# Third weight sum of a seven-product up-projection: from VectorE to an adding DMA on GpSimd's queue

## The edit

S3 is no longer summed by VectorE: GpSimd's DMA queue loads one part and, once it has landed, adds the other to it in SBUF. The first load of S1, which SyncE issued, goes to GpSimd's queue too. SyncE issues only A11, A12 and A22. Counts of semaphores follow. Two orders change besides: the token sums of part 3 are made in block 3 instead of block 2, and in the last step three of the hidden low parts come ahead of `take_c22`.

```diff
-    TOKEN_SUMS = {0: (), 1: (0,), 2: (1, 2, 3), 3: ()}
+    TOKEN_SUMS = {0: (), 1: (0,), 2: (1, 2), 3: (3,)}
...
-                for j in (A11, A12, S3, S1, A22):
-                    n = m + 3 if j == S1 else m + 2
-                    if n < STEPS:
-                        sp.wait_ge(S["value_or_piece_used"], product_of(m, j))
-                        load_piece(n, j)
+            for m in range(STEPS):
+                if m < 2:
+                    ready(sp, ("ub", FS - 3 + 2 * m))
+                for j in (A11, A12, A22):
+                    if m >= 2:
+                        sp.wait_ge(S["value_or_piece_used"], product_of(m - 2, j))
+                    load_piece(m, j)
...
-        def third_sum(m):
-
-            dve.wait_ge(*arrived(m, S3, 1))
-            step(dve.tensor_tensor(piece(pieceR, m, S3)[:, :, :], piece(pieceR, m, S3)[:, :, :], piece(pieceR, m, A11)[:, :, :], ALU.add), S["count_or_sum"], free=True)
...
             if more:
                 fourth_sum(m + 1)
-                third_sum(m + 1)
                 low_piece(m + 1, A11)
...
+            if not more:
+                for f in range(3):
+                    low_hidden(f)
             take_c22(m)
             if more:
                 low_piece(m + 1, S3)
                 low_piece(m + 1, S1)
             else:
-                for f in range(5):
+                for f in range(3, 5):
                     low_hidden(f)
...
             elif j == S3:
-                act.wait_ge(S["count_or_sum"], SUMS + 3 * m + 3)
+                act.wait_ge(*arrived(m, S3, 2))
...
-        def add_piece(m, j):
-
-            pool.wait_ge(*arrived(m, j, 1))
-            pool.dma_start(piece(pieceR, m, j)[:, :, :], up_piece(FS + m, int(j == S1), 0), accum_op=ALU.add).then_inc(arrived(m, j, 2)[0], 16)
-
-        for m in range(STEPS):
-            add_piece(m, S1)
+        def summed_piece(m, j, first, second):
+
+            out, done = piece(pieceR, m, j)[:, :, :], arrived(m, j, 1)
+            pool.dma_start(out, up_piece(FS + m, *first)).then_inc(done[0], 16)
+            pool.wait_ge(*done)
+            pool.dma_start(out, up_piece(FS + m, *second), accum_op=ALU.add).then_inc(done[0], 16)
+
+        ready(pool, ("ub", FS - 3))
+        summed_piece(0, S1, (1, 1), (1, 0))
+        summed_piece(0, S3, (1, 0), (0, 0))
+        ready(pool, ("ub", FS - 2))
+        summed_piece(1, S1, (1, 1), (1, 0))
+        ready(pool, ("ub", FS - 1))
+        summed_piece(1, S3, (1, 0), (0, 0))
+        summed_piece(2, S1, (1, 1), (1, 0))
+        for m in range(STEPS - 2):
+            pool.wait_ge(S["value_or_piece_used"], product_of(m, S3))
+            summed_piece(m + 2, S3, (1, 0), (0, 0))
+            if m + 3 < STEPS:
+                pool.wait_ge(S["value_or_piece_used"], product_of(m, S1))
+                summed_piece(m + 3, S1, (1, 1), (1, 0))
```

More of the change, by code:

```diff
@@ L703, in arrived @@
             return s_query_then_piece[m % 2], 16 * len(range(m % 2, NS, 3)) + 16 * (m // 2) + 16 * parts
[L704 to L707, removed]
+        at = m % 3 if j == S1 else 3 + m % 2
+        return s_value_then_piece[at], 32 * VALUE_HOMES.count(at) + 32 * (m // 3 if j == S1 else m // 2) + 16 * parts
     SUMS, TOOK = COMPARE + 1, 2 * len(COUNTED_STEPS)
@@ L714, in took @@
         return S["compare_or_take"], 2 * len(COUNTED_STEPS) + len(TAKEN) * m + TAKEN.index(what) + 1
-    TOKEN_ORDER = [("plain", 0), ("high", 0), ("plain", 1), ("plain", 2), ("plain", 3), ("high", 1), ("high", 2), ("high", 3), ("high", 4)]
+    TOKEN_ORDER = [("plain", 0), ("high", 0), ("plain", 1), ("plain", 2), ("high", 1), ("high", 2), ("plain", 3), ("high", 3), ("high", 4)]
     def tokens_at(what, p):
@@ L848, in load_piece @@
                 src = up_piece(f, 0, 1)
-            elif j == S3:
-                src = up_piece(f, 1, 0)
             else:
@@ L2258, in fourth_sum @@
         def fourth_sum(m):
-            dve.wait_ge(S["count_or_sum"], SUMS + 3 * m + 1)
+            dve.wait_ge(S["count_or_sum"], SUMS + 2 * m + 1)
             step(dve.tensor_tensor(piece(pieceR, m, S4)[:, :, :], piece(pieceR, m, S2)[:, :, :], piece(pieceR, m, A12)[:, :, :], ALU.add), S["count_or_sum"], free=True)
-        def third_sum(m):
-            dve.wait_ge(*arrived(m, S3, 1))
-            step(dve.tensor_tensor(piece(pieceR, m, S3)[:, :, :], piece(pieceR, m, S3)[:, :, :], piece(pieceR, m, A11)[:, :, :], ALU.add), S["count_or_sum"], free=True)
         def low_piece(m, j):
@@ L2344, in _ @@
                 fourth_sum(0)
-                third_sum(0)
                 for j in range(S4):
@@ L2921, in high_piece @@
             elif j == S2:
-                act.wait_ge(S["count_or_sum"], SUMS + 3 * m + 1)
+                act.wait_ge(S["count_or_sum"], SUMS + 2 * m + 1)
             elif j == A12:
@@ L2931, in high_piece @@
             else:
-                act.wait_ge(S["count_or_sum"], SUMS + 3 * m + 2)
+                act.wait_ge(S["count_or_sum"], SUMS + 2 * m + 2)
             step(act.activation(pieceH[j][:, :, :], piece(pieceR, m, j)[:, :, :], ACT.Copy), S["relu_or_high"], free=True)
```

## The computation

```python
xn2 = rms_norm(x, g_ffn)                       # 1024 channels
up = xn2 @ w_up                                # w_up: 1024 x 5632
a_up, b_up = up[..., :D_FF], up[..., D_FF:]    # D_FF = 2816
a_ext = jnp.concatenate([ffn_past.astype(a_up.dtype), a_up], axis=1)
a_c = causal_dwconv(a_ext, fcw, fcb)
x = x + (jax.nn.silu(a_c) * b_up) @ w_down
```

## Baseline

| | before |
|---|---|
| median of 3 runs | 1170.37 us (1168.33 to 1173.81) |
| profiled execution, its own time / span | 1173.81 / 1172.0 us |
| TensorE busy | 1082.4 us (92%) |
| VectorE busy | 850.5 us (73%) |
| ScalarE / GpSimd busy | 385.5 (33%) / 200.1 us (17%) |
| mean granted TensorE clock | 0.958 |
| chain that ended last | TensorE 65%, VectorE 21%, GpSimd 4% |

### One profiled run, no edit

One profiled execution on the slowest core, in us unless ns is written; L12 is line 12 of the kernel. 1 busy time (PEld: TensorE's weight loads), 2 busy tenths in 40 slices (PEclk: granted clock), 3 DMA queues, 4 the chain that ended last, 5 costly groups with the idle time before them and its releaser, 6 DMA issues.

```text
span 1172.0 us, 17107 instructions
## 1 busy us (share of the span) xinstructions
PE 1082.4 (92%) x6522; PEld 864.8 (74%) x6522; DVE 850.5 (73%) x1772; ACT 385.5 (33%) x817; POOL 200.1 (17%) x207
## 2 busy tenths in 40 slices
PE   5999999999779999997878899998999999999997
PEld 3667798665467753445454579998999999999997
DVE  5197999688789999978671164589899999863221
ACT  2111233222110134433232223335455655642221
POOL 0011210000010223317577100000110110001112
PEclk9999999999899999995698899999899999999999
DMA  9210550012324535517679223134565656223331
GB/s 314 55 72 2 187 197 1 1 72 79 138 104 173 153 97 171 193 53 245 206 222 354 81 69 108 37 94 112 125 144 146 138 140 141 84 75 94 107 96 36
DMA packets 129260, 143.96 MB, mean 123 GB/s; under 512 B 9279, under 2 KB 96218, under 8 KB 128150
## 3 DMA queue, kind: packets, MB, share of 16 engines
q1 hardware_dynamic: 101077, 81.39, 22.9%
q0 software_dynamic: 22752, 50.14, 15.3%
q10 hardware_dynamic: 5349, 11.34, 2.7%
HBM read 137.33 MB, written 5.51 MB: 122 GB/s over the span
## 4 chain that ended last, share of the span: by engine, by line
PE 65%; DVE 21%; POOL 4%; issue 4%; ACT 4%; DMA 2%; ACTq 0%; DVEq 0%; SPq 0%
PE G L1162 7%; PE G L947 7%; PE G L1452 6%; PE G L1453 6%; PE G L1454 6%; PE G L927 5%; PE G L1543 4%; PE G L1544 4%; PE G L1545 4%; POOL vsel L3092 3%; ACT late L2655 2%; DVE hT L1738 2%; DVE odd_taps L1738 2%; DVE junk L1832 2%; PE TB L1543 2%
## 5 line engine op out<-in xcount | busy, mean ns | idle before, releaser
L1162 PE MATMUL G<-xnT,wring 128*128 128x280 f32 x512 | 136.0, 419 | 10.3 <-ACT nats L2594 5.0
L1162 PEld LDWEIGHTS G<-xnT,wring 128*128 128x128 f32 x512 | 97.8, 197 | 39.2 <-issue 6.7
L3092 POOL DMA_INDIRECT ksel<-in_cache_k_dram,gather_row x64 | 67.5, 1055 | 322.8 <-DVE gather_row L2000 176.2
L1452 PE MATMUL G<-hfH,whi 128*128 128x274 f32 x352 | 103.0, 293 | 2.7 <-DVE wlo L2135 1.4
L1453 PE MATMUL G<-hfL,whi 128*128 128x274 f32 x352 | 102.1, 290 | 0.0
L1454 PE MATMUL G<-hfH,wlo 128*128 128x274 f32 x352 | 102.1, 290 | 0.0
L2933 ACT ACTIVATE pieceH<-piece 128x512 fp32r<-128x512 f32 x126 | 78.5, 628 | 62.6 <-PE G L1545 35.5
L2135 DVE TENSOR_TENSOR wlo<-wraw,whi 128x1408 fp32r<-128x1408 f32 (+1 forms) x20 | 35.2, 1758 | 76.5 <-ACT whi L2826 76.4
L2271 DVE TENSOR_TENSOR pieceL<-piece,pieceH 128x512 fp32r<-128x512 f32 x126 | 84.2, 683 | 0.2 <-ACT pieceH L2933 0.2
L3135 POOL DMA_DIRECT2D piece<-in_w_up_dram x18 | 23.2, 1291 | 312.0 <-DMA piece<-in_w_up_dram 312.0
L1452 PEld LDWEIGHTS G<-hfH,whi 128*128 128x128 f32 x352 | 66.8, 190 | 3.3 <-DVE wlo L2135 1.6
(11 more groups left out here) (477 smaller groups left out, 2792.4 us busy)
## 6 DMA issues: line engine op xcount, KB each, us to landing
piece<-in_w_up_dram SPq DMA_DIRECT2D x90, 256.0 KB, 3.0
wring<-in_w_in_dram SPq DMA_DIRECT2D x8, 2048.0 KB, 7.6
wraw<-in_w_down_dram SPq DMA_DIRECT2D x16, 704.0 KB, 4.6
qB<-scr_q SPq DMA_DIRECT2D x32, 256.0 KB, 3.7
wring<-in_w_in_dram ACTq DMA_DIRECT2D x3, 2048.0 KB, 10.0
piece<-in_w_up_dram POOLq DMA_DIRECT2D x18, 256.0 KB, 4.6
wring<-in_w_o_dram SPq DMA_DIRECT2D x2, 2048.0 KB, 14.4
wraw<-in_w_up_dram SPq DMA_DIRECT2D x8, 512.0 KB, 5.6
```

What stands on the lines that cost most here:

```text
L1162: last = pe.matmul(out[:, i, 0:b - a], w[:, j, c:c + P], x[:, j, a:b], start=(j == 0), stop=(j == depth - 1))
L1452: pe.matmul(out, w_hi, x_hi, start=start, stop=False)
L3092: pool.indirect_dma_start(dst[:, c, :], None, cache, bass.IndirectOffsetOnAxis(ap=gather_row[:, i // 4, (i % 4) * 2 + c:(i % 4) * 2 + c + ...
```

## Timing with the edit

The kernel now needs 2.5% more time.

The changed kernel takes 1200.18 us, median of 4 runs (1197.54 to 1201.47), against 1170.49 us (4 runs) for the kernel before it: a ratio of 1.0248, with a 95% interval of 1.0218 to 1.0279. That is 30 us slower. The forecast was 1167 us, between 1159 and 1180.

What follows compares the result with a forecast made beforehand. It took VectorE and TensorE as full in the up-projection loop. Freeing VectorE would save 9 us, perhaps 1 more at the head, but GpSimd near 11.1 us a step leaves about 3 to 4: 1167 us, between 1159 and 1180.

Steps and rivals of the forecast that it cites:

- what bounded the loop: In the up-projection loop TensorE and VectorE are both full; VectorE holds TensorE back 0.55 us of each 11.08 us step.
- the gain: Without VectorE's 0.60 us sum, TensorE's 10.53 us sets the step: 9 us less over 17 steps, before GpSimd's lag.
- what would take over: After the first steps GpSimd's loads, waits and additions set the loop's pace, near 11.1 us against TensorE's 10.53.
- the size of a round: One summed piece holds GpSimd for 3.9 to 4.3 us plus 0.1 plus 1.28; two take 10.6 to 11.4 us.
- A load behind an addition: On GpSimd's queue, a load standing behind the previous addition lands after 4.3 us, a plain one after 3.9.
- The wake from landing to the addition's issue: On GpSimd, 0.1 us a piece between the load's landing and the addition.
- The issue: An issue on GpSimd takes 1.28 us against 0.37 on SyncE; the second issue adds 1.28 us to each piece.
- its upper bound of 11.4 us: Upper end for GpSimd's two summed pieces in a loop step, 10.6 to 11.4 us.
- the likeliest case: GpSimd sets the loop's step near 11.1 us, leaving 3 to 4 us of gain: 1167 us; faster by over 0.5% 0.42.
- The way to the slower side: Each GpSimd wait 0.3 us longer, twelve loop steps of 11.7 us, end about 1178 us; slower overall 0.27.
- the pieces made ahead: Buffers ahead in the loop absorb 2 to 3 us of GpSimd's lag, so it sets the pace after about five steps.

## Afterwards

### Why the prediction was wrong

**The main cause.** The changed kernel is 30 us slower (1200.2 against 1170.5 us) because GpSimd makes two pieces a step, each by a load, a wait for its landing and an addition, one piece strictly behind the other. The next load lands 5.4 us (median) after an issue that comes 0.77 us behind the addition ahead of it; with 0.4 us for the wake (from a landing to GpSimd's next instruction) a piece takes 6.6 us and a step 13.16 us, where it was 11.08 before. VectorE waited for S1 15 times, 29.8 us in total. With the same four DMAs a step on the same queue, but both loads issued before the first wait, the kernel took 1165.4 us; with the first loads issued by SyncE and only the additions on GpSimd, 1163.7 us; with the third sum back on VectorE, 1171.1 us, as before the change.

**Right: what bounded the loop; too large: the gain.** The prediction read VectorE as full (39.22 of 40 us) and 0.55 us a step as TensorE held back by it. It expected the 0.60 us of VectorE's sum to free those 0.55 us, 9 us in all. Where GpSimd keeps up, a gain is there: with the first loads back on SyncE a step took 10.71 us and the kernel 7.4 us less than before (1163.7 against 1171.1). But that is 0.37 us a step, and not 0.55. The step was put at 10.53 us from the pace of the down-projection, 319 matmuls in 40 us; in the loop TensorE did 316 to 317 in 40 us in all three kernels in which GpSimd kept up without VectorE's third sum, and the steady step was 10.71 us in each.

**Right: what would take over.** It named the pair of serial waits on GpSimd as the next limit, by the sum of load, wake and second issue, and it put the two pieces above TensorE's step. It was these waits that took over.

**Wrong: the size of a round.** The prediction put one piece at 5.3 to 5.8 us and the step "near 11.1 us". Measured were 6.6 us and 13.16 us. Three terms were off:

- A load behind an addition was estimated at 4.3 us to landing; it took 5.4 us (4.8 to 6.8). It allowed 0.4 us for standing behind the addition. By the medians the addition lands 4.6 us after its own issue, so 3.8 us after the load's, and the load another 1.6 us later. For a load alone in the queue the estimate was nearer (3.9 estimated, 3.5 measured), and so the queue behind an addition costs 1.9 us. This term alone is +1.1 us a piece. In the kernel before, GpSimd's queue had one addition a step and no piece load, so none of its rows has this neighbour.
- The wake from landing to the addition's issue was put at 0.1 us; it was 0.3 to 0.7 us, about 0.4, so +0.3 us a piece.
- The issue was put at 1.28 us ahead of the next; the next followed after 0.77 us, -0.5 us a piece.

Together that is 0.9 us a piece and 1.8 us a step on top of its upper bound of 11.4 us, which gives 13.2 us, the measured step.

**Wrong: how the likeliest case was chosen.** Its own bounds gave 10.6 to 11.4 us a step, and loads that follow an addition all the time belong to the upper end; it took 11.1. That choice is worth 14 times 0.3 us, 4 us; the three terms above are worth 14 times 1.8 us, 25 us. An error on a round counts 28 times in 14 steps: 1 us is 28 us. A range of 21 us for a sum with such a factor was too narrow. The way to the slower side that it named (0.3 us more on each wait, from busy DMA engines and from load and addition on one queue; 11.7 us a step, 1178 us) had the right sign. Of its two reasons the one queue holds, at about three times that size; busy engines do not: with the DMA engines busy for 0.87 of the time instead of 0.65, and the same transfers, the loop ran at 10.71 us, and in the changed kernel SyncE's loads landed after 3.0 us as before.

**Wrong: how long the pieces made ahead would last.** It said about five steps. GpSimd's loads and additions at the head of the loop stood in one line too, and in the third step VectorE already waited 2.18 us for S1: steps of 10.36 and 10.79 us, then 13.65.

**The adding itself.** With a second DMA that overwrote instead of adding, a round was about 5.1 us and the kernel took 1161.4 us (one run). So about 1.5 us of the 6.6 us hang on the adding, and without them the two rounds would just have fitted.

The Trainium skill, "DMA: Bandwidth & Descriptors", section "Anatomy of one DMA — SWDGE (gpsimd) path", fits one GpSimd DMA as about 2.0 us plus bytes over 436 GB/s. For 256 KB that would be an estimate of 2.6 us; here a plain load alone in the queue took 3.5 us and one behind an addition 5.4 us, and the measurements decide. Its section "Two DMAs through the same engine are not ordered" asks for a wait on the first DMA's semaphore before a dependent one is issued; an addition depends on the load of its own piece, but not on the other piece's DMAs, and the order with both loads first keeps a wait before each addition and loads the second piece without one, at 1165.4 us. That a missing wait would spoil the sum no run here shows.

### What to carry to other kernels

When work moves from a full engine to a queue, price the queue's whole round: issue, landing behind whatever stands ahead of it, wake, and the next issue, times the number of rounds in a step; an engine that is busy for 12 of 40 us can be the limit. Where a load must land before a DMA that depends on it, issue all independent loads first, or from another engine, and only then wait: that order alone was worth 35 us here (1165.4 against 1200.2). Here the rounds were put at 10.6 to 11.4 us against a step of 11.08, and one landing time, 1.1 us too short and counted twice a step, turned the sign. Where a sum comes that close, take the landing from a row with the same neighbour in the queue, and where there is none, measure it first.

### What the runs showed of the hardware

- Load and addition of 256 KB on GpSimd's queue, median from issue to landing: load alone in the queue 3.5 us, with both loads ahead of the additions 3.4 us, closely behind another plain DMA 3.9 us, 0.77 us behind an addition 5.4 us. An addition took 4.6 us in the kernels before and after, and 5.3 to 5.8 us in three others (third sum back on VectorE 5.5, both loads first 5.3, first loads on SyncE 5.8). SyncE's loads stayed at 3.0 us beside these additions, and at 3.1 us with the DMA engines busy for 0.87 of the time; with both loads first on GpSimd's queue they took 4.1 us, at 0.84.
- An issue with adding shows as 1.28 us on GpSimd and one without as 0.75 to 0.77 us, except right behind an adding one, where it too shows as 1.28 us. Yet the issue after an adding one starts 0.77 us later: the span drawn is not what the next one has to wait.
- Adding costs time on the DMA engines. With the first loads on SyncE, from 850 to 1000 us, the additions were 6.76 MB in 13621 packets and took 36.8% of the 16 engines' time, and SyncE's loads 17.41 MB in 35033 packets and 42.6%: at the same packet size 2.2 times the time for a byte. With seven DMAs of 256 KB a step, of which two add, they were busy for 0.84 to 0.87 of 880 to 920 us. The stretch of the kernel whose second DMAs overwrite instead of adding, with the same bytes, shows 0.62:

```profile
880.00:920.00 40.00, 40.00 (x317) 39.99 (x316) 38.67 (x75) 24.62 (x55) 10.66 (x15) 1.00 0.62 178
```
